# Third weight slot loaded early, down product ahead of the next turn, and an interleaved tail in a mixture-of-experts decoder kernel

### Which function is being tuned?

```python
h = rmsnorm(x, norm_ffn)
# top-1 of 4 groups, then top-2 of the 8 experts in it; comb holds the two weights p1, p2 of a row
for e in range(32):
    hid = silu(h @ e_gate[e]) * (h @ e_up[e])          # 1024 -> 256
    y = y + comb[:, e:e+1] * (hid @ e_down[e])         # 256 -> 1024
x = x + y
h = rmsnorm(x, norm_ple)
ple = sigmoid(h @ w_ple_gate) * (p @ w_ple_proj)       # 1024 -> 1024, 256 -> 1024
x = x + ple
return rmsnorm(x, norm_final)
```

### What was edited?

The third slot is loaded as soon as the normalized rows are stored, without the waits for the table, the plan and the first gather; for that the routing scratch and the logits are moved out of the slot's place. In each expert block the down product of block b - 1 stands ahead of the turn of block b + 1. In the tail: ScalarE waits for the `yd` store only if there are overflow blocks; PE waits for the last taken block only before the first gate product; all five row tiles are fetched into buffers of their own; the gate weights are loaded in two halves, the second behind the fetch of the second tile; the raw rows are turned and the normalizing rate is applied as the scale of the sigmoid; embedding projections, turns and gate products are interleaved on PE.

```diff
@@ experts, buffers
-    yg = [behind0([P, 2, D]) for _ in range(2)]
-    sq = behind0([P, NTILE, D])
+    yg = [behind0([P, 2, D]) for _ in range(NTILE)]
+    sq = behind0([P, 2, D])
-    xn = [behind2([P, D]) for _ in range(2)]
-    routing = arena.room(C_AT, C_AT + SLOT)
+    routing = arena.room(HT2_AT, C_AT)
-    Lg = arena.at(LG_AT, [P, NTILE, 36])
+    Lg = shared["logits"][:, :].rearrange("p (n x) -> p n x", n=NTILE)
...
@@ projected(g): banks of the embedding projections
-            return bank[2 + g % 4][0:ROWS[n], :]
+            return bank[2 + g % 2][0:ROWS[n], :]
@@ sync
-        sp.wait_ge(S["table_ready"], 1)
-        sp.wait_ge(S["plan_ready"], 1)
-        sp.wait_ge(rows_gathered[0], 16)
         load_gate_up(sp, 2, 2, gate_up_loaded[2])
         load_down(sp, 2, 2, down_loaded[2])
...
         sp.wait_ge(S["block_ready"], E_PAIRS - 1)
-        sp.dma_start(WG, a["w_ple_gate"][0].rearrange("(p k) m -> p k m", k=KD)).then_inc(S["gate_weights_loaded"], 16)
+        load_gate_half(sp, 0)
...
         for n in range(NTILE):
-            if n >= 2:
-                sp.wait_ge(S["row_added"], 2 * n - 2)
-            sp.dma_start(yg[n % 2][0:ROWS[n]], ...).then_inc(rows_fetched[n % 2], 16)
+            sp.dma_start(yg[n][0:ROWS[n]], ...).then_inc(rows_fetched[n], 16)
+            if n == 1:
+                load_gate_half(sp, 1)
@@ scalar
-        act.wait_ge(rows_stored[0], 16 * (E_PAIRS // 2))
         with act.If(extra > 0):
+            act.wait_ge(rows_stored[0], 16 * (E_PAIRS // 2))
...
         def gate_sigmoid(g):
+            act.wait_ge(S["rate_ready"], n + 1)
...
-            A_(sgp[g % 2][0:r], two_halves(bank, g), ACT.Sigmoid)...
+            A_(sgp[g % 2][0:r], two_halves(bank, g), ACT.Sigmoid, scale=ssq[0:r, n:n + 1])...
...
+        for n in range(NTILE):
+            take_embedding(n)
+        for g in range(4):
+            take_projection(g)
+        square_row(0)
+        take_projection(4)
+        for n in range(1, NTILE):
+            square_row(n)
         for n in range(NTILE):
             gate_sigmoid(2 * n)
             gate_sigmoid(2 * n + 1)
-            if n:
-                last_norm(n - 1)
-        last_norm(NTILE - 1)
+            for g in ((5,), (6, 7), (8, 9), (), ())[n]:
+                take_projection(g)
+            last_norm(n)
@@ vector
+        combine(0)
+        take_turned(0)
+        take_turned(1)
+        rate(0)
+        for n in range(1, NTILE):
+            combine(n)
+            rate(n)
+        dve.wait_ge(S["final_gain_loaded"], 16)
         for n in range(NTILE):
             add_embedding(2 * n)
+            if n + 1 < NTILE:
+                take_turned(2 * n + 2)
+                take_turned(2 * n + 3)
             add_embedding(2 * n + 1)
-            if n:
-                last_norm(n - 1)
-        last_norm(NTILE - 1)
+            last_norm(n)
@@ tensor
         for b in range(E_PAIRS):
             gate_up(b)
+            if b:
+                down(b - 1)
             if b + 1 < E_PAIRS:
                 turn(b + 1)
-            if b:
-                down(b - 1)
             turn_hidden(b)
         down(E_PAIRS - 1)
...
-        pe.wait_ge(S["block_taken"], extra + E_PAIRS)
...
+        pe.wait_ge(S["emb_taken"], NTILE)
+        for g in range(4):
+            project_embedding(g)
+        turn_row(0)
+        project_embedding(4)
+        pe.wait_ge(S["block_taken"], extra + E_PAIRS)
         pe.wait_ge(S["gate_weights_loaded"], 16)
         gate(0)
-        turn_normed(2)
-        turn_normed(3)
+        turn_row(1)
+        pe.wait_ge(S["gate_weights_loaded"], 32)
         gate(1)
-        turn_normed(4)
+        project_embedding(5)
         gate(2)
+        turn_row(2)
         gate(3)
+        project_embedding(6)
+        project_embedding(7)
         gate(4)
+        turn_row(3)
+        gate(5)
+        project_sample_embedding()
+        gate(6)
+        turn_row(4)
+        gate(7)
+        sample_gate()
```

More of the change, by code:

```diff
@@ L97 @@
 HT2_AT = HN_AT + NTILE * D
-LG_AT = HT2_AT + 2 * KD * P
 NARENA = C_AT + SLOT
@@ L1418, in experts @@
              "row_marks_ready rows_may_move rows_taken rows_turned sigmoid_ready silu_ready store_indices_copied table_ready "
-             "table_summed x_stored y_ready y_stored tiles_summed").split()
+             "table_summed x_stored y_ready y_stored tiles_summed rate_ready").split()
     S = {n: sem(n) for n in names}
@@ L1427, in experts @@
     rows_stored = [sem(f"rows_stored{k}") for k in range(2)]
-    rows_fetched = [sem(f"rows_fetched{k}") for k in range(2)]
+    rows_fetched = [sem(f"rows_fetched{k}") for k in range(NTILE)]
     def weights_of(name, pair):
@@ L1438, in load_down, with load_gate_half @@
         sp.dma_start(weights[w][:, :, 4096:6144], weights_of("expert_down", pair).rearrange("e (p k) m -> p e (k m)", k=2)).then_inc(done, 16)
+    def load_gate_half(sp, q):
+        sp.dma_start(WG[:, :, 512 * q:512 * q + 512], a["w_ple_gate"][0].rearrange("(p k) m -> p k m", k=KD)[:, :, 512 * q:512 * q + 512]).then_inc(S["gate_weights_loaded"], 16)
     def projected(g):
@@ L1494, in sync @@
         for n in range(NTILE):
-            if n >= 2:
-                sp.wait_ge(S["row_added"], 2 * n - 2)
-            sp.dma_start(yg[n % 2][0:ROWS[n]], yd.rearrange("(i t) d -> t i d", i=2)[n * P:n * P + ROWS[n]]).then_inc(rows_fetched[n % 2], 16)
+            sp.dma_start(yg[n][0:ROWS[n]], yd.rearrange("(i t) d -> t i d", i=2)[n * P:n * P + ROWS[n]]).then_inc(rows_fetched[n], 16)
+            if n == 1:
+                load_gate_half(sp, 1)
         for n in range(NTILE):
@@ L1598, in scalar, with square_row @@
                 A_(yb[0][:, 512:1024], bank[5], ACT.Copy).then_inc(S["block_taken"], 1)
[L1600 to L1604, removed]
+        def square_row(n):
+            r = ROWS[n]
             act.wait_ge(S["row_added"], 2 * n + 2)
-            A_(sq[0:ROWS[n], n, :], X1[0:ROWS[n], n, :], ACT.Square, accum_out=ssq[0:ROWS[n], n:n + 1]).then_inc(squares_summed, 1)
+            A_(sq[0:r, n % 2, :], X1[0:r, n, :], ACT.Square, accum_out=ssq[0:r, n:n + 1]).then_inc(squares_summed, 1)
             act.wait_ge(mean_square_ready, 2 * NTILE + n + 1)
-            A_(ssq[0:ROWS[n], n:n + 1], ssq[0:ROWS[n], n:n + 1], ACT.Sqrt).then_inc(root_ready, 1)
+            A_(ssq[0:r, n:n + 1], ssq[0:r, n:n + 1], ACT.Sqrt).then_inc(root_ready, 1)
         def gate_sigmoid(g):
             n, r = g // 2, ROWS[g // 2]
+            act.wait_ge(S["rate_ready"], n + 1)
             act.wait_ge(S["gate_ready"], g + 1)
@@ L1614, in gate_sigmoid @@
                 act.wait_ge(S["emb_added"], g - 1)
-            A_(sgp[g % 2][0:r], two_halves(bank, g), ACT.Sigmoid).then_inc(S["gate_sigmoid_ready"], 1)
+            A_(sgp[g % 2][0:r], two_halves(bank, g), ACT.Sigmoid, scale=ssq[0:r, n:n + 1]).then_inc(S["gate_sigmoid_ready"], 1)
         def last_norm(n):
@@ L1619, in last_norm @@
             act.wait_ge(S["emb_added"], 2 * n + 2)
-            A_(sq[0:r, n, :], X1[0:r, n, :], ACT.Square, accum_out=ssq[0:r, n:n + 1]).then_inc(squares_summed, 1)
+            A_(sq[0:r, n % 2, :], X1[0:r, n, :], ACT.Square, accum_out=ssq[0:r, n:n + 1]).then_inc(squares_summed, 1)
             act.wait_ge(mean_square_ready, 3 * NTILE + n + 1)
@@ L1759, in vector, with combine, rate @@
                 v.tensor_tensor(hid[0], sg[0], bank[2][:, DE:2 * DE], ALU.mult).then_inc(S["hidden_ready"], 1)
-        for n in range(NTILE):
+        def combine(n):
             r = ROWS[n]
-            dve.wait_ge(rows_fetched[n % 2], 16 * (n // 2 + 1))
+            dve.wait_ge(rows_fetched[n], 16)
             for i in range(2):
-                g = 2 * n + i
-                ins = v.scalar_tensor_tensor(X1[0:r, n, :], yg[n % 2][0:r, i], (p1, p2)[i][0:r, n:n + 1], X1[0:r, n, :], ALU.mult, ALU.add)
+                ins = v.scalar_tensor_tensor(X1[0:r, n, :], yg[n][0:r, i], (p1, p2)[i][0:r, n:n + 1], X1[0:r, n, :], ALU.mult, ALU.add)
                 ins.then_inc(S["row_added"], 1)
-                dve.wait_ge(S["row_added"], g + 1)
+                dve.wait_ge(S["row_added"], 2 * n + i + 1)
+        def rate(n):
+            r = ROWS[n]
             dve.wait_ge(squares_summed, 2 * NTILE + n + 1)
@@ L1771, in vector @@
             dve.wait_ge(root_ready, 2 * NTILE + n + 1)
[L1772 to L1775, removed]
-            if n:
[L1777 to L1781, removed]
+            v.reciprocal(ssq[0:r, n:n + 1], ssq[0:r, n:n + 1]).then_inc(S["rate_ready"], 1)
         def add_embedding(g):
@@ L1785, in add_embedding @@
             r = ROWS[n]
+            dve.wait_ge(S["emb_projection_taken"], g + 1)
             dve.wait_ge(S["gate_sigmoid_ready"], g + 1)
@@ L1910, in tensor, with project_embedding @@
             last.then_inc(S["emb_turned"], 1)
-        pe.wait_ge(S["emb_taken"], NTILE)
-        for g in range(2 * NTILE - 2):
+        def project_embedding(g):
             n, q = g // 2, g % 2
-            if g >= 4:
```

(42 more changed lines are left out.)

### Where does the old version spend its time?

One profiled execution on the slowest core, in us unless ns is written; L12 is line 12 of the kernel. 1 busy time (PEld: TensorE's weight loads), 2 busy tenths in 40 slices (PEclk: granted clock), 3 DMA queues, 4 the chain that ended last, 5 costly groups with the idle time before them and its releaser, 6 DMA issues.

```text
span 955.8 us, 10963 instructions
## 1 busy us (share of the span) xinstructions
PE 834.3 (87%) x4636; PEld 534.2 (56%) x4636; DVE 333.6 (35%) x563; ACT 170.3 (18%) x303; POOL 106.2 (11%) x134
## 2 busy tenths in 40 slices
PE   4999999999989888989999973999787878856996
PEld 3877888788877776568755542333332323323442
DVE  4226666498014341445321254111010101114444
ACT  3214320000023310130001020011111010123244
POOL 0001364100200031200000002011101010000000
PEclk8999999999989979799999985999898999977998
DMA  9230222213420020033649212999999999871001
GB/s 257 72 88 23 67 66 86 70 51 110 111 67 2 3 67 23 28 67 138 223 175 395 88 56 82 421 419 419 421 419 421 421 421 423 329 266 57 1 35 58
DMA packets 69821, 165.99 MB, mean 174 GB/s; under 512 B 7818, under 2 KB 48086, under 8 KB 57349
## 3 DMA queue, kind: packets, MB, share of 16 engines
q1 hardware_dynamic: 63725, 151.52, 42.0%
q0 software_dynamic: 6048, 13.77, 4.7%
HBM read 155.41 MB, written 17.90 MB: 181 GB/s over the span
## 4 chain that ended last, share of the span: by engine, by line
PE 83%; DVE 5%; issue 5%; ACT 4%; DMA 2%; POOL 0%; SPq 0%; POOLq 0%; DVEq 0%; ACTq 0%
PE PB L985 36%; PE PB L1834 14%; PE PQ L1949 6%; PE PQ L1228 6%; PE PQ L1842 6%; PE PB L1827 2%; DMA yd<-arena,idxT 1%; PE PQ L1054 1%; PE PB L1917 1%; PE PQ L1202 1%; PE PB L1173 1%; PE PQ L1234 1%; PE PB L1253 1%; PE PQ L1942 1%; PE PQ L1917 1%
## 5 line engine op out<-in xcount | busy, mean ns | idle before, releaser
L985 PE MATMUL PB<-arena 128*128 128x272 f32 x1472 | 348.1, 398 | 6.7 <-ACT arena L551 1.8
L985 PEld LDWEIGHTS PB<-arena 128*128 128x128 f32 x1472 | 280.9, 193 | 70.9 <-ACT arena L551 3.7
L1834 PE MATMUL PB<-arena 128*64 128x512 f32 x512 | 129.4, 664 | 30.8 <-issue 28.6
L1834 PEld LDWEIGHTS PB<-arena 128*64 128x64 f32 x512 | 44.6, 152 | 104.5 <-issue 104.0
L1738 DVE TENSOR_TENSOR arena<-arena,PB 128x256 f32<-128x256 f32 x16 | 6.7, 421 | 201.4 <-ACT arena L1566 201.4
L1842 PE MATMUL PQ<-arena 128*64 128x512 f32 x256 | 58.4, 598 | 1.1 <-ACT arena L1570 1.1
L1228 PE MATMUL PQ<-arena 128*128 128x512 f32 x128 | 56.2, 595 | 1.6 <-DVE arena L870 1.6
L1949 PE MATMUL PQ<-arena 128*128 128x512 f32 x128 | 56.1, 598 | 0.0
L1949 PEld LDWEIGHTS PQ<-arena 128*128 128x128 f32 x128 | 24.5, 194 | 29.5 <-issue 29.4
L1228 PEld LDWEIGHTS PQ<-arena 128*128 128x128 f32 x128 | 23.9, 190 | 29.8 <-issue 27.7
L1511 POOL DMA_INDIRECT yd<-arena,idxT x16 | 16.0, 1002 | 212.6 <-ACT arena L1577 202.7
(11 more groups left out here) (330 smaller groups left out, 829.5 us busy)
## 6 DMA issues: line engine op xcount, KB each, us to landing
arena<-in_expert_gate SPq DMA_DIRECT2D x16, 2048.0 KB, 29.3
arena<-in_expert_up SPq DMA_DIRECT2D x16, 2048.0 KB, 34.8
arena<-in_expert_down SPq DMA_DIRECT2D x16, 2048.0 KB, 35.2
arena<-in_w_in SPq DMA_DIRECT2D x34, 512.0 KB, 4.1
arena<-in_x_prompt SPq DMA_DIRECT2D x8, 512.0 KB, 11.1
arena<-in_w_out SPq DMA_DIRECT2D x1, 4096.0 KB, 13.8
hd<-arena SPq DMA_DIRECT2D x8, 512.0 KB, 3.6
arena<-in_w_ple_gate SPq DMA_DIRECT2D x1, 4096.0 KB, 15.2
```

Of the source, the lines that this page charges most:

```text
L985: last = pe.matmul(PB[n % 2][:, h, 0:HT], w, x[:, h * HT:(h + 1) * HT], start=(k == 0), stop=(k == len(ops) - 1))
L1834: last = pe.matmul(bank[2][64 * e:64 * e + 64, :].rearrange("p (q f) -> p q f", q=2), xgT[x][:, k, 64 * e:64 * e + 64], gu, start=(k == 0) ...
```

### What were the times without the change?

| what | us |
|---|---|
| median of 3 timed runs | 957.95 |
| profiled execution, its own time | 957.64 |
| its span in the trace | 955.8 |
| PE busy | 834.3 (87%) |
| DVE, ACT, POOL busy | 333.6, 170.3, 106.2 |
| routing on DVE and PE, from the last logits to the table | 566.1 to 587.0 |
| first to last gate and up product of the experts | 595.9 to 827.8 |
| last down product ends on PE | 836.5 |
| gate products of the tail on PE | 880.2 to 946.4 |

### Faster or slower?

Run time went down by 1.1%.

The changed kernel takes 948.79 us (median of 4 runs, 948.32 to 950.34) against 958.02 us before: a ratio of 0.9893, 95% interval 0.9866 to 0.992. The profiled execution took 949.17 us with a span of 947.4.

A forecast was written before the change was run, and what follows sets the result against it. DMA bounds the experts from 593 to 833 us; in the tail, first tile at 844.5, gate(2) at 873.5, 57.5 us of PE to 931, then 9: span near 940 against 955.8, time 942.5 us, range 934 to 950.

The forecast's parts named there:

- The early third slot: Experts: its load moved from 592.44 to about 567 saves 4.5 us, what the old stream still had to carry.
- The block order: Expert blocks: the rows' turn comes later, perhaps 1 us in each block that PE bounds; counted as nothing.
- The stores and the first rows: Tail: the yd store lands near 839, the first tile is added at about 844.5, 8.5 us sooner than 853.06.
- The stall at the third half tile of the gate products: Tail: gate(2) needs take_turned(2), behind five combines and rates on DVE, some 29 us after 844.5, so 873.5.
- The end: Behind the last gate product: the last sigmoid, norm and store take 9 us as before.

### Why was the prediction right in direction and too large in size?

The main cause of the measured 9.2 us (0.9893 of the time before) is the new tail: with the early slot and the block order both put back, so that only the tail was new, the kernel took 950.09 us against 958.8 before, measured beside it, and its stretch from the last down product to the end was 110.7 us against 119.3. The stated time was 942.5 us with a range of 934 to 950; 948.79 lies in it, near its slow end, and the gain was forecast at 15.5 us. Point by point:

**The early third slot was sized too large, and this is one of the two steps that failed.** The forecast was that the early load saves not the time of its 6 MiB but the 4.5 us that the old stream still owed when the first block's products ended. The mechanism is right: behind the first gather the fourth block's up weights land after 29.8 us instead of 35.0 (old block order in both kernels). But the lead isn't kept. When the stream starts again with few loads queued, DMA moves 279 GB/s in the first 5 us behind the issue of the fourth block's load and 408 over the first 80, against 421 and 420 without the early load; an estimated 2.3 us are lost there (that the short queue is the reason is argued, not tested). The last expert weights land 2.9 us sooner with the old block order and 2.2 with the new one, and the stretch from the first gather to the last down product became 2.5 us shorter (248.4 to 245.9) where 4.5 were forecast. The forecast had named shallow load queues as a way to a slower time, but put nothing for them into its sum.

**The block order was counted as nothing, which is about right.** The argument was that 1 us in each block bound by PE hides behind later waits for weights. PE does lose 0.95 us in each of the steps that PE bounds (13.08 us from block to block instead of 12.13). With the old order put back alone the experts are 2.3 us shorter, but 1.4 of these are the last gate and up product, which happened to run in 7.09 us in that trace; in the kernel before, with the same order, it took 8.78, and 8.46 to 8.61 in four traces with the new order. The other 0.9 us are less than those four traces differ among themselves.

**The stores and the first rows came a little sooner than forecast.** The last store was expected to land 7 us behind the last down product and landed 5.9 behind it (10.9 before). The forecast read its 13.5 us off the second last store; that one fell to 8.08 us, and the last from 8.96 to 3.96. The first combine was expected 12.5 us behind the last down product and came after 11.8 (16.6 before). With all gate weights loaded ahead of the last stores again, in two halves, the last store took 7.25 us instead of 3.96 and the first combine came after 15.0: placing the second half later is worth 3.2 us. The first gate product now starts 7.8 us behind the first combine instead of 27.1. The embedding projections of the first two row tiles, 7.1 us on PE, now run while PE waits for the first rows; the others still take their time, between the gate products. No run separates the moved projections from the turning of raw rows and from ScalarE's dropped wait.

**The stall at the third half tile of the gate products was forecast: PE would get its input 29 us behind the first combine. It came at 28.35.** It is also what kept the tail from being worth much more. With the two DVE operations that take the second tile's turned rows moved ahead of the fourth tile's combine, the kernel took 938.84 us, 10 less than the changed one. The trace of it shows 5.7 to 5.9 us by that move: a wait of 3.9, and products that ran 1.8 longer at a lower clock behind it. Another 2.5 are a clock that happened to be higher at the start of the tail, and the rest is open. The forecast had the wait in its sum, but took every half tile at the full-clock 6.9 us, where the one behind the wait took 8.83; PE needed 58.6 us from there on instead of 57.5.

**The end was taken "as before", 9 us, and took 11.5. This is the other step that failed.** The last norm of the fourth tile now stands ahead of the samples' sigmoid, so ScalarE loads its tables once more, 1.28 us, after the last gate product. With that order put back alone the stretch is 9.7 us (9.5 before). The Trainium skill, "ScalarE: Activation LUTs", section "What ACT_TABLE_LOAD costs", gives about 1283 ns for the load, which the trace agrees with, and a drain of about 1380 ns beside it; the trace shows none here: the load starts 0.08 us behind the last product, and the sigmoid 0.01 us behind the load.

The sum of these, 2.0 - 0.7 - 0.7 + 1.1 + 2.5 us, turns the forecast 15.5 us into about 11.3; the traces, counted from the first gather, show 11.7. The remaining 2.4 down to the 9.2 of the medians are of the size by which the first 588 us, which the change doesn't slow, differ from one execution to the next (588.05 to 594.87 in eight traces), and no run here assigns them to the change.

### What carries over to other kernels?

A load moved earlier is worth at most what the old stream still owed when the next load becomes possible (about 5 us here, not the 15 of its transfer), and less if the stream is slower at its start, as here (2 to 3 us were left at the end of the experts). Look for what frees the next buffer. When work of several tiles is interleaved, place the small operation that another engine waits for right behind its input, not behind a loop over all tiles: one such move took 5.7 to 5.9 us out of the trace, and the median fell by 10, as much as by the whole change (9.2). And hiding a norm behind products can put a ScalarE table load on the path at the end.

### What did the runs show of the hardware?

An idle gap of PE costs more than its length, and not the same each time. In the changed kernel a wait of 4.07 us stood before the eight transposes of the first tile, which then took 1.97 us. In the kernel that takes the second tile early the wait was 2.14 us and they took only 1.16; but in the kernel with only the new tail a wait of 2.02 us was followed by 1.97 again:

```profile
850.23 1.97 PE L1943 MATMUL PB<-cst,arena 128*128 128x128 f32 x8 [2.02 <-DVE arena L1772]
```

So the length of the wait alone doesn't tell the clock behind it. The Trainium skill, "TensorE: Matmul & The Clock Gate", Part 1, says of the slow products at the start of a kernel that their count is "run-variable"; these rows, from the middle of kernels, show a spread of the same kind.

A small store waits behind the large load issued ahead of it. The last yd store is issued 7.2 us behind the first gate weights. It took 3.96 us when these were 2 MiB (839.19 - 832.04), 7.25 us with 4 MiB in two loads (839.42 - 832.27), and 8.96 us with 4 MiB in one load (838.45 - 831.31, the kernel before). The store ahead of it, issued 1.9 to 2.0 us behind the weights, took 8.08, 8.76 and 13.52 us; in each of the three kernels it landed about when the first load did, 0.2 to 0.4 us apart: 842.07 and 842.48, 842.98 and 842.79, 846.77 and 846.46.
